# Layers and experts of a decoder trunk: unrolled program against loops on the engines

**Profiler page.** One profiled execution on the slowest core, in us unless ns is written; L12 is line 12 of the kernel. 1 busy time (PEld: TensorE's weight loads), 2 busy tenths in 40 slices (PEclk: granted clock), 3 DMA queues, 4 the chain that ended last, 5 costly groups with the idle time before them and its releaser, 6 DMA issues.

```text
span 1843.7 us, 31183 instructions
## 1 busy us (share of the span) xinstructions
PE 1751.7 (95%) x12859; PEld 1654.5 (90%) x12859; DVE 1363.4 (74%) x1654; ACT 1146.4 (62%) x1487; POOL 72.5 (4%) x90
## 2 busy tenths in 40 slices
PE   7699999999999999999999999999999999999987
PEld 6689899999999988998998998999989989989977
DVE  4583655545777466988888898898888888888865
ACT  3445554445645645777776776776776777677664
POOL 1020100000120020000000000000000000000000
PEclk9889999999999999999999999999999999999999
DMA  6724445554553353999999999999999999999970
GB/s 161 219 92 137 141 157 183 184 185 136 171 166 96 117 181 114 337 326 330 339 341 320 341 331 313 330 355 312 329 360 313 330 352 326 329 344 331 331 245 24
DMA packets 361439, 462.07 MB, mean 251 GB/s; under 512 B 15627, under 2 KB 323445, under 8 KB 361293
## 3 DMA queue, kind: packets, MB, share of 16 engines
q1 hardware_dynamic: 357872, 454.63, 74.3%
q0 software_dynamic: 976, 2.63, 1.0%
q10 hardware_dynamic: 2445, 2.76, 0.4%
HBM read 457.33 MB, written 2.62 MB: 249 GB/s over the span
## 4 chain that ended last, share of the span: by engine, by line
PE 69%; issue 14%; DVE 6%; ACT 4%; DMA 4%; POOLq 1%; DVEq 1%; POOL 0%; ACTq 0%
PE bank L448 20%; PE bank L450 20%; PE bank L449 20%; DVE w_lo L1234 3%; DMA raw_ring<-moe_w 2%; DMA raw_ring<-w_in 2%; PE bank L754 2%; PE bank L745 2%; PE bank L457 2%; ACT w_hi L894 1%; PE bank L575 1%; PE bank L479 1%; DVE us_lo L1445 0%; POOLq L1123 0%; DVE gB L1208 0%
## 5 line engine op out<-in xcount | busy, mean ns | idle before, releaser
L1234 DVE TENSOR_TENSOR w_lo<-raw_ring,w_hi 128x1024 fp32r<-128x1024 f32 x870 | 1038.6, 1228 | 319.7 <-ACT w_hi L894 314.4
L894 ACT ACTIVATE w_hi<-raw_ring 128x1024 fp32r<-128x1024 f32 x870 | 888.1, 1055 | 291.5 <-PE bank L450 201.9
L448 PE MATMUL bank<-w_hi,us_hi 128*128 128x256 f32 x1792 | 511.6, 285 | 0.5 <-DVE act_lo L1456 0.5
L449 PE MATMUL bank<-w_lo,us_hi 128*128 128x256 f32 x1792 | 505.1, 282 | 0.0
L450 PE MATMUL bank<-w_hi,us_lo 128*128 128x256 f32 x1792 | 503.8, 281 | 0.0
L449 PEld LDWEIGHTS bank<-w_lo,us_hi 128*128 128x128 f32 x1792 | 337.6, 188 | 5.2
L448 PEld LDWEIGHTS bank<-w_hi,us_hi 128*128 128x128 f32 x1792 | 336.0, 187 | 5.9 <-issue 0.7
L450 PEld LDWEIGHTS bank<-w_hi,us_lo 128*128 128x128 f32 x1792 | 338.9, 189 | 0.0
L448 PE MATMUL bank<-u_hi,w_hi 128*128 128x256 f32 x1024 | 295.3, 288 | 19.4 <-ACT hF L919 16.6
L450 PE MATMUL bank<-u_hi,w_lo 128*128 128x256 f32 x1024 | 290.7, 284 | 0.0
L449 PE MATMUL bank<-u_lo,w_hi 128*128 128x256 f32 x1024 | 290.7, 284 | 0.0
(11 more groups left out here) (265 smaller groups left out, 1889.4 us busy)
## 6 DMA issues: line engine op xcount, KB each, us to landing
raw_ring<-moe_w SPq DMA_DIRECT2D x672, 512.0 KB, 5.8
raw_ring<-w_in SPq DMA_DIRECT2D x76, 512.0 KB, 4.7
raw_ring<-dense_w SPq DMA_DIRECT2D x66, 512.0 KB, 4.1
raw_ring<-w_out SPq DMA_DIRECT2D x16, 512.0 KB, 4.7
raw_ring<-ple_gate SPq DMA_DIRECT2D x16, 512.0 KB, 4.6
raw_ring<-w_branch_a SPq DMA_DIRECT2D x8, 512.0 KB, 4.0
raw_ring<-w_branch_b SPq DMA_DIRECT2D x8, 512.0 KB, 4.0
raw_ring<-ple_proj SPq DMA_DIRECT2D x8, 256.0 KB, 3.0
```

The costliest lines, as they stand in the source:

```text
L448: mm(dst, s_hi[:, k, :], m_hi_part[:, k, :], start=start and k == 0, stop=False, skip_group_check=True)
L449: mm(dst, s_hi[:, k, :], m_lo_part[:, k, :], start=False, stop=False, skip_group_check=True)
L894: fn(hi, raw, ACT.Copy).then_inc(hi_done, 1)
L1234: v.tensor_tensor(lo, raw, hi.bitcast(F32), ALU.subtract).then_inc(lo_done, 1)
```

**Timings so far.**

- median of 3 runs: 1841.7 us (1841.47 to 1845.49)
- the profiled execution: 1845.49 us, span in the trace 1843.7 us
- TensorE busy, products: 1751.7 us (95%)
- VectorE busy: 1363.4 us (74%)
- ScalarE busy: 1146.4 us (62%)
- GpSimd busy: 72.5 us (4%)
- read from HBM: 457.33 MB, 249 GB/s over the span
- instructions: 31183

**Reference program.**

```python
D_MODEL = 1024; SEQ = 256; DEPTH = 2; FFN_DENSE = 2816; N_EXPERTS = 8; TOP_K = 2; FFN_EXPERT = 3584; PLE_DIM = 256
# Per layer l:
#   u = RMSNorm(h)
#   [aq, ak, av, hq, hf, hi, hg, ga, gb] = u @ W_in[l]
#   ya = SWA-GQA(aq, ak, av; sinks, shared T5 bias) @ Wa[l]
#   yb = HGRN2(hq, hf, hi; lower bound lb[l]) * silu(hg) @ Wb[l]
#   h += (sigmoid(ga) * ya + sigmoid(gb) * yb) @ W_out[l]
#   h += SwiGLU(RMSNorm(h))  (even l)  or  Top2of8-SwiGLU(RMSNorm(h))  (odd l)
#   h += sigmoid(RMSNorm(h) @ W_pg[l]) * (p[l] @ W_pp[l])
# return RMSNorm(h)
def _swiglu(u, w1, w3, w2):
    return (jax.nn.silu(u @ w1) * (u @ w3)) @ w2
def _moe(u, router_w, w1, w3, w2):
    ...
    for e in range(N_EXPERTS):
        out = out + gate[..., e:e + 1] * _swiglu(u, w1[e], w3[e], w2[e])
    return out
```

**Patch.** The Python loops over the layers (TensorE, ScalarE, GpSimd, VectorE) and over the experts (SyncE, TensorE, ScalarE, VectorE) become loops that the engines' sequencers run. `Fori(0, n)` gives the loop's number in a register, so every wait value, address and slice that depends on l or e is now taken from a register, and each `if l < 1` becomes a branch at run time. SyncE keeps its two layers unrolled. The instructions on data, their order and the buffers stay the same.

```diff
@@ sync
-            for e in range(NE):
+            with sp.Fori(0, NE) as e:
                 swiglu(EXPERT, K_EXPERTS, NX_E // SPLIT * e, moe_w1[0, e], moe_w3[0, e], moe_w2[0, e])
@@ tensor
-                    for e in range(NE):
+                    with pe.Fori(0, NE) as e:
                         expert(e)
...
-            for l in range(DEPTH):
+            with pe.Fori(0, DEPTH) as l:
                 mixer(l)
-                if l < 1:
+                with pe.If(l < 1):
                     dense(l)
-                else:
+                with pe.Else():
                     moe()
@@ scalar
-                    for e in range(NE):
+                    with act.Fori(0, NE) as e:
                         expert(e)
...
-            for l in range(DEPTH):
+            with act.Fori(0, DEPTH) as l:
                 for j in range(4):
                     u_part(0, l, j)
-                if l < 1:
+                with act.If(l < 1):
                     split_hi(1, 0)
...
-                fn(p_hi[:], p_T[:, l:l + 1].rearrange("p a k s -> p (a k) s"), ACT.Copy).then_inc(p_hi_ready, 1)
-                if l < 1:
+                fn(p_hi[:], p_T[:, bass.ds(l, 1)].rearrange("p a k s -> p (a k) s"), ACT.Copy).then_inc(p_hi_ready, 1)
+                with act.If(l < 1):
                     swiglu_all(DENSE, K_DENSE, 0, 0, 0, d_used, d_silu, d_mul, d_hi, d_act, d_result)
-                else:
+                with act.Else():
                     moe()
...
@@ gpsimd
-            for l in range(DEPTH):
+            with pool.Fori(0, DEPTH) as l:
@@ vector
-                    own_sink = sink[:, l:l + 1, :].to_broadcast([P, 2, QH])
+                    own_sink = sink[:, bass.ds(l, 1), :].to_broadcast([P, 2, QH])
...
-                    last = v.tensor_scalar(gate_slot[:, t, :], slot_iota, pos[:, t, e:e + 1],
-                                           gate[:, t, e:e + 1], ALU.is_equal, ALU.mult)
+                    last = v.tensor_scalar(gate_slot[:, t, :], slot_iota, pos[:, t, bass.ds(e, 1)],
+                                           gate[:, t, bass.ds(e, 1)], ALU.is_equal, ALU.mult)
...
-                        sel_slots(slice(e + 1, e + 2))
+                        sel_slots(bass.ds(e + 1, 1))
...
-                    for e in range(NE):
+                    with dve.Fori(0, NE) as e:
                         expert(e)
...
-            for l in range(DEPTH):
-                v.tensor_copy(gain[:], params[:, l:l + 1, :].rearrange("p a n -> p (a n)"))
+            with dve.Fori(0, DEPTH) as l:
+                v.tensor_copy(gain[:], params[:, bass.ds(l, 1), :].rearrange("p a n -> p (a n)"))
                 dve.drain()
                 normed(0, l, gain[:, G_MIX:G_MIX + DT])
-                if l < 1:
+                with dve.If(l < 1):
...
-                if l < 1:
+                with dve.If(l < 1):
                     remainders()
                     swiglu_all(DENSE, K_DENSE, 0, 0, 0, d_used, d_silu, d_mul, d_hi, d_act, False, d_result)
-                else:
+                with dve.Else():
                     moe(remainders)
```

More of the change, by code:

```diff
@@ L1585, in remainders @@
                     dve.wait_ge(p_hi_ready, l + 1)
-                    v.tensor_tensor(p_lo[:], p_T[:, l:l + 1].rearrange("p a k s -> p (a k) s"), p_hi[:].bitcast(F32),
+                    v.tensor_tensor(p_lo[:], p_T[:, bass.ds(l, 1)].rearrange("p a k s -> p (a k) s"), p_hi[:].bitcast(F32),
                                     ALU.subtract).then_inc(p_split, 1)
-                if l < 1:
+                with dve.If(l < 1):
                     remainders()
                     swiglu_all(DENSE, K_DENSE, 0, 0, 0, d_used, d_silu, d_mul, d_hi, d_act, False, d_result)
-                else:
+                with dve.Else():
                     moe(remainders)
-                if l < 1:
+                with dve.If(l < 1):
                     split_lo(K_DENSE + ND - 1 + SPLIT, 0)
```

**Outcome.** The edit cost 4.7% of the run time.

The changed kernel takes 1930.35 us (median of 4 runs, 1928.42 to 1933.74) where the kernel before takes 1843.18 us (median of 4): a ratio of 1.0474, with a 95% interval of 1.0457 to 1.0492, that is 87 us more. The prediction was 1871 us, 1846 to 1920 us: the direction was right, the size was three times too small.

A forecast was written before the change was run, and what follows sets the result against it. The prediction took TensorE to set the pace where most of the change acts. It added 10 us of register arithmetic and 19 us of jumps to 1841.7 us, about 1871 us, with a range of 1846 to 1920 us.

The forecast's parts named there:

- TensorE sets the pace of the experts: Experts: TensorE was said to set the pace, 132.5 us per expert, idle only 3.7 to 4.4 us in 300.
- Register arithmetic costs 10 us in the mixers: Mixers, dense part and embedding: register arithmetic for waits, partly in series between two engines, was to add 10 us.
- Ten jumps on TensorE's path: Expert and layer loops: seven backward jumps, one in the layer loop, and those over untaken arms; ten, 19 us.
- 1.9 us for each jump: TensorE's jumps: each may wait for instructions, sized like the 1.9 us idle before L479; ten times, 19 us.
- A stall of several us in each expert would stay whole: Eight experts: transfers have little left to catch up with, so stalls would stay whole; near 1915 us, no separate chance.
- The lead of the ring of weights: Experts' weight ring: its lead was held to speak against a larger loss; no size of its own.

**Why the prediction had the direction right and the size wrong.**

The main cause of the 87 us is that TensorE stands still after each backward branch of its expert loop until its instructions have been fetched again, in blocks of 16384 bytes. With that one loop on the engine and everything else unrolled, the kernel takes 1896.2 us against 1842.6: 53.6 us. Each of the seven branches takes 4.85 to 5.9 us there, and the products queued ahead cover part of it; TensorE idles 2.3 to 3.4 us at the branch and again 1.4 to 2.9 us a few products later, and then works for a while at the granted clock of 0.50. That the loss goes by branches is shown by the changed kernel with two experts in each turn: with three backward branches in place of seven it took 1891.1 us, 39 us less.

- **"TensorE sets the pace of the experts."** Right. With an eighth of the experts' weight bytes moved, the unrolled kernel took 1841.9 us against 1842.4, with the same 132.5 us per expert.
- **"Register arithmetic costs 10 us in the mixers."** Wrong, it costs nothing that can be seen. With only the layer loops on the engines, the first mixer ran as before (the stage behind it starts at 254.6 us against 254.35 us), and an expert that takes all its values from registers but has no branch ahead of it takes 132.6 to 133.4 us against 132.5. That the term brought the sum nearer to the measured time was luck. The sequencer's register steps take 32 to 73 ns each where they were read, and the engines work on meanwhile.
- **"Ten jumps on TensorE's path."** The count was right: seven back to the next expert, one back to the next layer and two over an arm not taken. But the jumps of other engines were left out, and at one place they count: with the layer loops alone on the engines, ScalarE and VectorE go on only 2.9 and 3.6 us after their jumps at the end of layer 0, and TensorE waits 3.56 us for ScalarE there, against 1.14 before. Left out as well was that ScalarE loads its activation table in each turn of its expert loop, 8 times in place of once, 1.28 us each; no run shows what that costs by itself.
- **"1.9 us for each jump."** This is the step that failed: the term of 19 us for ten jumps was far too small, as the seven backward ones of TensorE's expert loop alone cost 53.6 us. The figure was borrowed from an idle time ahead of the experts, before products that only keep the clock up, where the one branch takes 89 ns and is no far jump. The changed kernel loses 10.5 us in each expert turn, and with TensorE's loop alone 7.1 us. Two things were left out: that a jump stops the engine twice, once for the block of instructions it lands in and once for the block behind it, and that the products after it run at the half clock. Over the seven turns of the changed kernel TensorE's idle time grew by 53.4 us, 44.9 of them at the two stops, and its busy time, for the same products, by 20.4; it was at the half clock for 68.3 us, against 3.4 before.
- **The trace before had a better figure.** Its one far jump on TensorE, from the end of the experts over the arm for overfull ones, stands in it with 4.4 us:

```profile
L789 PEldq COMPARE_BRANCH  x2: 89/2260/4432, 704.9 to 1784.9; - x2
```

and in the waits of TensorE from 1700 to 1800 us with 3.2 us of idle time:

```profile
PE bank L448 <- issue: 3.2, 1, 3.2
```

Ten times 3.2 us would have been 1874 us without the register term: nearer the right mechanism and still low, as the second stop, the clock and the traffic are not in it.

- **"A stall of several us in each expert would stay whole", priced at 1915 us.** The mechanism was named and thought less likely; it is what happened, and its price was still 15 us short. The lead of the ring of weights, held against it, does not help when TensorE itself stands. The experts have no idle time to catch up with: TensorE was idle for 13.7 us in seven turns before.

Where the rest of the 87 us lies: the layer loops alone cost 12.2 us, most of it around three far jumps of TensorE of 3.5 to 4.3 us, with 0.9, 3.0 and 3.6 us of idle time behind them, and at the longer wait for ScalarE ahead of the first. The expert loops of the three other engines alone cost 9.8 us. Of these only SyncE's shows a stop, about 5 us in which it issues no load at each branch; that the split weights ready ahead of TensorE cover most of it fits, but was not measured by itself. The three parts together make 75.6 us, 12 us less than the change; by the intervals of the four differences (an estimate) these 12 us are uncertain by about 8. In the full change TensorE's branches take 6.5 to 6.8 us and not 4.85 to 5.9, and the second stops add up to 22.2 us in seven turns and not 12.6. All told TensorE is idle 20.0 us longer over the seven turns than with its own loop alone: 2.2 us at the first stops, 9.6 at the second, 8.2 at its waits for VectorE at an expert's end. That SyncE's stop and the burst of loads after it do this fits, but it was not isolated.

What makes the branch long or short is when its block starts. In the changed kernel the block starts 3.9 to 4.2 us after the branch, while the weight queue moves 353 to 363 GB/s; with TensorE's loop alone 2.4 to 3.4 us after it, at 319 to 336 GB/s; and with an eighth of the experts' weight bytes, at 58 to 66 GB/s, 1.0 to 1.1 us. From the block's start to the end of the branch it is 2.4 to 2.6 us in all three. With the light transfers the branches take 3.4 to 3.7 us and the loss falls from 53.6 to 34.1 us. So a third of it goes with the traffic of the weights, mostly at the first stop (7.0 us in seven turns against 20.5), and two thirds stay without it. That a branch refetches at all agrees with the Trainium skill, page "Runtime: NRT & Kernel Launch", section "Instruction fetch mechanics": prefetch is sequential, and a taken branch to a target outside the two blocks at hand has to wait for a DMA. The trace agrees for TensorE, with a new block of 16384 bytes behind each of the seven branches. Of the shorter loops, SyncE's turn of 308 recorded instructions stopped it for 4.4 to 5.2 us each time; ScalarE's and VectorE's of about 200 and 250 went back in 0.04 to 0.3 us, and when a turn was made twice as long their next instruction came 3.8 to 6.2 us after two of the three branches. Why the third went back at once stays open.

**What to carry to other kernels.**

In this kernel the loops cost by their far jumps, not by the registers that their waits and addresses then need. Price each backward branch of a long body on the pace-setting engine from a far jump that the trace already has (its branch's duration and the idle time behind it), count the stop behind the next block and the half clock after it too, and expect more where the transfers are at full load. Look at the other engines' jumps too where the engines work in series, and at instructions that a loop adds to a turn. If program size demands a loop, put more work into one turn: two experts per turn gave back 39 of the 87 us, and the expert loops of the three engines with slack, one of them with a stop of 5 us per turn, cost 1.4 us a turn together.

**What the runs showed of the hardware that was not expected.**

- A taken far branch on TensorE stops it in two places: 4.14 and 3.66 us at one turn of the changed kernel, 1.08 and 1.85 us with light transfers.
- The duration of the branch goes with the traffic: 3.4 to 3.7 us with the experts' transfers at 41 GB/s, 4.85 to 5.9 us at 314 GB/s with the other engines unrolled. The difference lies ahead of the start of the fetched block; from there to the end of the branch it is 2.4 to 2.6 us in both.
- The body of TensorE's loop is about 1,900 instructions long, and its start is fetched again at every turn; bodies of about 200 and 250 on ScalarE and VectorE go round in 0.3 us or less, and one of 308 on SyncE takes 4.4 to 5.2 us.
- ScalarE's expert loop loads its activation table once a turn, 8 loads of 1283 ns where the unrolled program has one.
- The unrolled experts keep 132.5 us at 333 GB/s and at 43 GB/s: a DMA share of 0.99 in the windows did not mean that the transfers set the pace.
